# Layer 0 of a two-layer decoder trunk: memory rows split on VectorE, their load and roots earlier, attention steps in other slots

## The chip, the core and the metric

The program runs on one core of one Trainium2 chip. TensorE (PE) multiplies; VectorE (DVE), ScalarE (ACT) and GpSimd (POOL) prepare its operands and read its results out of PSUM; SyncE (SP) issues the large DMA loads. Each engine takes its instructions strictly in the order written, and waits on semaphores for the others. The metric is the device time of one execution in microseconds, lower is better.

## What is computed

Two layers over 256 tokens of width 1024, in float32. In each layer:

```python
h = rms_norm(x, norm_mix[l])
qkv = (h @ w_in[l]).reshape(B, S, 3, N_HEADS_MIX, HEAD_DIM)      # 16 heads of 64
# heads 0-3: differential attention (two softmaxes of half heads, p1 - lam * p2)
# heads 4-9: dilated mixture, heads 10-15: block attention; q and k are rms-normed and rotated
x = x + mix.reshape(B, S, MIX_WIDTH) @ w_out[l]
x = x + memory_cross_attention(rms_norm(x, norm_cross[l]), rms_norm(mem, norm_mem[l]),
                               w_mq[l], w_mkv[l], w_mo[l], qn_mem[l], kn_mem[l])
x = x + swiglu(rms_norm(x, norm_ffn[l]), w_gate_up[l], w_down[l])
```

In the memory attention, keys and values are `mem_n @ w_kv`, where `mem_n` is the normed memory of 256 rows.

## The kernel before

**Split products.** Each float32 operand is split into a rounded part and the rest. ScalarE rounds (`whi <- raw`, L660), VectorE subtracts (`wlo <- raw, whi`, L996), and TensorE adds three products: hi by hi, hi by lo, lo by hi. Activations are split in the same way (`thi`, `tlo`), and so are the columns of mem (`mhi` by ScalarE in `mem_hi`, L696; `mlo` by GpSimd in `mem_lo_part`, L550).

**Units and slots.** Weights arrive in units of 1 MB, in a ring of three buffers (unit u lies in `raw`, `whi`, `wlo` number u mod 3). Units 0 to 11 are w_in, 12 and 13 w_mkv, 14 to 17 w_out, then w_mq and w_mo. SyncE loads unit u once unit u - 3 has been both rounded and subtracted. TensorE's work in the attention stage is cut into slots g of four matmuls (`filler(g)`, the matmuls of L1674); unit u takes slots 6u to 6u + 5. In its six slots stand two token tiles t by three parts, in the order hi-hi, hi-lo, lo-hi; in layer 0, chunks c = 1 and 2 (units 2 to 5), `THIRD_PIECES` puts both hi-lo pieces (the ones that read `wlo`) last, in slots 6u + 4 and 6u + 5.

**Side work at slots.** All four engines run a loop over g, and tables say at which g each puts its side steps into its own queue. Nothing but a semaphore makes an engine wait for another; the table only fixes the order within a queue. The steps that matter here, in the order in which they depend on each other:

- ScalarE copies a finished chunk out of PSUM (`chunk_out`, L739) and squares it (`square`, L749).
- VectorE sums the squares (`reduce_squares`, L1159) and normalises keys or queries by a chain of small steps (`norm_k`, `norm_q`, tables `CHAIN_AT`; first step L1196, L1169, L1203 or L1176).
- GpSimd rotates them (`rope_k`, `rope_q_raw`, `rope_q_scaled`, L570 to L573). TensorE transposes them at `QKT_AT` (L1773), and ScalarE and VectorE copy them out (`qkT_out`: L760, L764, L769, L758, L1223).
- TensorE computes scores at `SCORES_AT` (L1799). VectorE masks them and takes the maximum at `S_AT` (`mask_max`, L1242), ScalarE takes exponentials (`exps`, L776), VectorE combines or divides (`combine`, L1251 to L1256, at `S_AT` + `COMBINE_AFTER`; `divide`, L1283 and L1285, at `N_AT`).
- TensorE transposes the probabilities at `T_AT` (L1822), ScalarE copies them (`probT_out`, L785), TensorE weighs the values at `V_AT` (L1836 to L1838, L1858); the first `weigh_v` also waits for the third `qkT_out`.
- For the memory: `mem_hi` at `MEM_HI_AT`, `mem_lo_part` on GpSimd between its rotations, the load of mem by rows into the same buffer once all four are through, ScalarE's squares of it at `MEM_SQ_AT` (L864), and VectorE's request for their roots at `MEM_ROOT_AT`; GpSimd computes the root (L526) and VectorE takes it two slots later.

Weight rounding and subtraction stand at `HI_AT` and `LO_AT`, 6(u - 2) and 6(u - 2) + 1 unless an entry says otherwise.

## Time and profile before

| | us |
|---|---|
| median of 3 runs | 682.52 |
| lowest and highest run | 681.85, 682.68 |
| the profiled execution's own time | 681.85 |
| its span, first to last instruction | 680.1 |
| TensorE busy | 671.5 |
| VectorE busy | 501.1 |
| ScalarE busy | 393.4 |
| GpSimd busy | 116.8 |

The span is the time from the first to the last instruction; 1.75 us lie around it. Busy time is the sum over an engine's instructions; idle time of an engine costs only where another engine waits for what it does late. Times of rows count from the start of the span.

### The profile page before, as it was taken

How to read it: one execution, taken by the hardware profiler on the slowest of the kernel's cores; microseconds unless marked ns; L12 is line 12 of the kernel's file. 1: busy time of each engine (PE TensorE's matmuls, PEld its weight loads, DVE VectorE, ACT ScalarE, POOL GpSimd, SP SyncE). 2: the span in 40 equal slices, each digit the busy share in tenths (PEclk: the TensorE clock that was granted, in tenths of full speed). 3: DMA queues.
4: the chain of work that ended last, by engine and by line, in shares of the span. 5: the costliest groups of instructions: out<-in, count | busy, mean ns of one | idle time of the engine just before them, and what ended most of it. 6: DMA issues, size and time to landing. Idle time of an engine off the chain costs nothing.

```text
span 680.1 us, 10599 instructions
## 1 busy us (share of the span) xinstructions
PE 671.5 (99%) x3706; PEld 559.1 (82%) x3706; DVE 501.1 (74%) x949; ACT 393.4 (58%) x641; POOL 116.8 (17%) x121
## 2 busy tenths in 40 slices
PE   8999999999999999999999999999999999999997
PEld 7878867878888888888888877778798888888886
DVE  6799887587766666666678798776877666666665
ACT  7877877477444444444475679655864444444442
POOL 3386130254000000000034230211720000000000
PEclk9999999999999999999999999999999999999999
DMA  9874641237566666666447625224267666666641
GB/s 332 299 291 155 217 137 51 91 100 240 136 196 192 195 196 192 194 190 199 166 154 244 210 74 186 93 92 108 82 201 205 193 194 190 188 186 185 186 123 62
DMA packets 121903, 117.74 MB, mean 173 GB/s; under 512 B 2832, under 2 KB 95632, under 8 KB 121744
## 3 DMA queue, kind: packets, MB, share of 16 engines
q1 hardware_dynamic: 121296, 116.27, 54.9%
q10 hardware_dynamic: 576, 1.06, 0.4%
q8 instruction: 18, 0.29, 0.2%
q14 instruction: 13, 0.11, 0.0%
HBM read 116.28 MB, written 1.05 MB: 173 GB/s over the span
## 4 chain that ended last, share of the span: by engine, by line
PE 79%; DVE 11%; ACT 6%; DMA 2%; issue 2%; SPq 0%; DVEq 0%; ACTq 0%
PE ps L2056 23%; PE ps L1674 12%; PE ps L2063 12%; PE ps L2104 6%; PE ps L2105 6%; PE ps L2106 6%; PE ps L1747 3%; DVE wlo L996 3%; DMA raw<-in_w_in 2%; PE ps L2085 2%; PE ps L1989 2%; DVE sq L1242 2%; PE ps L1564 1%; PE ps L1822 1%; PE ps L1858 1%
## 5 line engine op out<-in xcount | busy, mean ns | idle before, releaser
L996 DVE TENSOR_TENSOR wlo<-raw,whi 128x2048 fp32r<-128x2048 f32 (+1 forms) x93 | 208.3, 2257 | 41.6 <-ACT whi L660 41.2
L660 ACT ACTIVATE whi<-raw 128x2048 fp32r<-128x2048 f32 (+1 forms) x100 | 185.0, 1875 | 16.3 <-PE ps L2106 7.7
L2056 PE MATMUL ps<-both,whi 128*128 128x512 f32 x672 | 167.2, 391 | 0.0
L2056 PEld LDWEIGHTS ps<-both,whi 128*128 128x128 f32 x672 | 123.4, 188 | 23.8
L2063 PEld LDWEIGHTS ps<-both,wlo 128*128 128x128 f32 x672 | 91.7, 190 | 6.5
L2063 PE MATMUL ps<-both,wlo 128*128 128x256 f32 x672 | 94.1, 283 | 0.0
L1674 PE MATMUL ps<-whi,both 128*128 128x512 f32 x352 | 90.6, 395 | 0.4 <-ACT qkv L739 0.3
L934 ACT ACTIVATE qkv<-ps 128x512 f32<-128x512 f32 x42 | 25.1, 597 | 110.5 <-PE ps L2063 110.5
L1674 PEld LDWEIGHTS ps<-whi,both 128*128 128x128 f32 x352 | 64.7, 188 | 14.7 <-issue 1.1
L2104 PE MATMUL ps<-whi,ahi 128*128 128x512 f32 x176 | 69.2, 393 | 0.0
L2105 PE MATMUL ps<-wlo,ahi 128*128 128x512 f32 x176 | 69.0, 392 | 0.0
L2106 PE MATMUL ps<-whi,alo 128*128 128x512 f32 x176 | 68.5, 389 | 0.0
L516 POOL TENSOR_TENSOR wlo<-raw,whi 128x2048 fp32r<-128x2048 f32 x7 | 32.1, 4604 | 182.0 <-DVE wlo L1543 179.0
L1489 DVE TENSOR_TENSOR qkv<-ps,qkv 128x512 f32<-128x512 f32 x42 | 28.9, 688 | 44.7 <-ACT qkv L934 44.6
L942 ACT ACTIVATE qkv<-qkv 128x256 f32<-128x256 f32 x44 | 18.4, 418 | 66.5 <-DVE qkv L1494 66.5
L1674 PE MATMUL ps<-wlo,both 128*128 128x512 f32 x176 | 47.1, 393 | 0.0
L776 ACT ACTIVATE sq<-sq,nm 128x128 f32<-128x128 f32 x80 | 35.4, 449 | 13.2 <-DVE nm L1242 13.1
L2106 PEld LDWEIGHTS ps<-whi,alo 128*128 128x128 f32 x176 | 33.1, 188 | 7.2
L1674 PEld LDWEIGHTS ps<-wlo,both 128*128 128x128 f32 x176 | 32.7, 188 | 7.1 <-DVE wlo L996 0.3
L2104 PEld LDWEIGHTS ps<-whi,ahi 128*128 128x128 f32 x176 | 33.2, 189 | 6.0
L2105 PEld LDWEIGHTS ps<-wlo,ahi 128*128 128x128 f32 x176 | 33.2, 189 | 5.3
L1505 DVE TENSOR_TENSOR qkv<-qkv 128x256 f32<-128x256 f32 x44 | 18.7, 426 | 21.1 <-ACT qkv L942 21.0
(220 smaller groups left out, 913.5 us busy)
## 6 DMA issues: line engine op xcount, KB each, us to landing
raw<-in_w_gate_up SPq DMA_DIRECT2D x88, 512.0 KB, 5.0
raw<-in_w_down SPq DMA_DIRECT2D x22, 1024.0 KB, 5.0
raw<-in_w_in SPq DMA_DIRECT2D x20, 1024.0 KB, 5.1
raw<-in_w_out SPq DMA_DIRECT2D x8, 1024.0 KB, 5.1
raw<-in_w_mkv SPq DMA_DIRECT2D x4, 1024.0 KB, 5.3
raw<-in_w_in SPq DMA_DIRECT2D x8, 256.0 KB, 5.2
raw<-in_w_in SPq DMA_DIRECT2D x4, 512.0 KB, 8.9
raw<-in_w_mq SPq DMA_DIRECT2D x4, 512.0 KB, 3.5
```

Of the source, the lines that this page charges most:

```text
L516: pool.tensor_tensor(wlo[s][:, 0:n], raw[s][:, 0:n], whi[s][:, 0:n].bitcast(F32), ALU.subtract)\
L660: ins = act.activation(whi[s][:, cols], raw[s][:, cols], ACT.Copy)
L776: ins = act.activation(prob[n % 4][:, a:b], prob[n % 4][:, a:b], ACT.Exp, bias=nm[:, n, t:t + 1], scale=-1.0, accum_out=zs[:, n, t:t + 1])
L934: act.activation(small_gu[b], gu_banks(b, 1), ACT.Copy).then_inc(small_out.sem, 1)
L996: ins = dve.tensor_tensor(wlo[s][:, cols], raw[s][:, cols], hi, ALU.subtract)
L1489: dve.tensor_tensor(gu[b], gu_banks(b, 0), small_gu[b], ALU.add).then_inc(gu_done.sem, 1)
L1674: ins = pe.matmul(ps[:, acc, :], x_part[:, k0 + k, t * P:(t + 1) * P], w_part[s][:, 512 * k:512 * k + 512], start=first and k == 0 and par ...
L2056: pe.matmul(ps[:, bank, :], whi[s][:, a:a + P], both[:, :, k, :], start=(k == 0), stop=False)
L2063: ins = pe.matmul(ps[:, bank, 0:256], wlo[s][:, a:a + P], thi[:, k, :], start=False, stop=(k == KC - 1))
L2104: pe.matmul(acc, ahi[b][:, tok], whi[s][:, a:a + 512], start=first, stop=False)
L2105: pe.matmul(acc, ahi[b][:, tok], wlo[s][:, a:a + 512], start=False, stop=False)
L2106: ins = pe.matmul(acc, alo[b][:, tok], whi[s][:, a:a + 512], start=False, stop=last)
```

## The change

In words, all of it in layer 0:

- The subtract for mem's columns, four times 128x512, moves from GpSimd to VectorE, and stands with ScalarE's rounding at `MEM_AT` = 40, 47, 48, 49 (the rounding was at 40, 41, 42, 55).
- The load of mem by rows moves from behind unit 13 to behind unit 11 in SyncE's queue, with its wait for the four subtracts. The squares move from slot 71 to 60, the request for the roots from 75 to 65, and the root is taken at once.
- Chunk 2 (units 4 and 5) loses the order with `wlo` last. The transposes of keys 0 move from slot 36 to 32.
- `CHAIN_AT` goes from 13, 25, 37, 54 to 14, 25, 41, 53, and several roundings and subtracts of weights move: unit 4 from 13 and 14 to 12 and 13; unit 5 from 24 and 25 to 18 and 19; the subtracts of unit 6 from 26 to 25, 7 from 36 to 37, 8 from 38 to 37, 12 from 66 to 61, 13 from 70 to 67, 14 from 75 to 73.

```diff
                         load(layer, u, [(view(u, 4), w_in[:, 4 * h:4 * h + 4, cols])])
...
+                        if layer == 0 and u == MEM_AFTER:
+
+                            sp.wait_ge(m_lo.sem, 4)
+                            sp.dma_start(mem_sb[:], mem.rearrange("b (t p) d -> p (b t) d", p=P)).then_inc(s_mem.sem, 16)
                 for h in range(2):
                     load(layer, U_MKV + h, [(view(U_MKV + h, 4), w_mkv[:, 4 * h:4 * h + 4, :])])
-                if layer == 0:
-                        sp.wait_ge(m_lo.sem, 4)
-                        sp.dma_start(mem_sb[:], mem.rearrange("b (t p) d -> p (b t) d", p=P)).then_inc(s_mem.sem, 16)
...
-            def mem_lo_part(q):
-
-                pool.wait_ge(m_hi.sem, q + 1)
-                pool.tensor_tensor(two_chunks(mlo, q), two_chunks(mem_cols, q), two_chunks(mhi, q).bitcast(F32),
-                                   ALU.subtract).then_inc(m_lo.sem, 1)
...
+            def mem_lo_part(q):
+
+                dve.wait_ge(m_hi.sem, q + 1)
+                dve.tensor_tensor(two_chunks(mlo, q), two_chunks(mem_cols, q), two_chunks(mhi, q).bitcast(F32),
+                                  ALU.subtract).then_inc(m_lo.sem, 1)
...
                 for g in range(6, LAST + 1):
+                    for q in range(4):
+                        if layer == 0 and g == MEM_AT[q]:
+                            mem_lo_part(q)
...
                     if layer == 0 and g == MEM_ROOT_AT:
                         dve.wait_ge(s_memss.sem, 1)
                         ask_root(dve.tensor_scalar(nv[:, 0:T], mem_ss[:], 1.0 / D, EPS, ALU.mult, ALU.add))
+                        take_root()
+                        dve.tensor_copy(mem_r[:], ny[:, 0:T]).then_inc(s_memr.sem, 1)
...
-                    if u == 1 or layer == 0 and u in (2, 3, 4, 5):
+                    if u == 1 or layer == 0 and u in (2, 3):
...
-                    elif layer == 0 and c in (1, 2):
+                    elif layer == 0 and c == 1:
                         t, part = THIRD_PIECES[p % 6]
...
-CHAIN_AT = ((13, 25, 37, 54), (14, 26, 45, 53))
+CHAIN_AT = ((14, 25, 41, 53), (14, 26, 45, 53))
```

Where it moves instructions. TensorE, the last slots of chunk 2 (`whi1`, `wlo1` are unit 4, number 2 is unit 5; L1773 and in the changed kernel L1770 are the transposes of keys 0). Before:

```order
L1674 MATMUL ps<-whi1,both 128x512 [waits hi_done1]
L1674 MATMUL ps<-whi1,both 128x512 x7
L1674 MATMUL ps<-wlo1,both 128x512 [waits lo_done1]
...
L1674 MATMUL ps<-wlo2,both 128x512 [waits lo_done2]
L1674 MATMUL ps<-wlo2,both 128x512 x3
L1773 MATMUL ps<-ident_turn,qkv 128x128 [waits rotary_gains_loaded,roped_keys]
```

With the change:

```order
L1671 MATMUL ps<-whi1,both 128x512 [waits hi_done1]
L1671 MATMUL ps<-whi1,both 128x512 x3
L1671 MATMUL ps<-wlo1,both 128x512 [waits lo_done1]
...
L1671 MATMUL ps<-wlo2,both 128x512 [waits lo_done2]
L1671 MATMUL ps<-wlo2,both 128x512 x3
L1770 MATMUL ps<-ident_turn,qkv 128x128 [waits rotary_gains_loaded,roped_keys]
L1770 MATMUL ps<-ident_turn,qkv 128x128 x7
L1671 MATMUL ps<-whi2,both 128x512 x4
```

The first reader of `wlo1` moved from behind sixteen matmuls of unit 4 to behind four, and the transposes from behind chunk 2 to four slots before its end.

VectorE, around the first normalisation of keys (L1159 / L1154 reduce, L1196 / L1191 the first step and L1214 / L1209 the last of norm_k(0), L996 / L985 the subtract of a unit). Before:

```order
L1159 TENSOR_REDUCE g32<-sqc 128x32 [waits sqr]
L1196 TENSOR_SCALAR nv<-g32 128x2x8 [waits reduced]
...
L1214 TENSOR_TENSOR qkv<-qkv,ny 128x2x256
L996 TENSOR_TENSOR wlo1<-raw1,whi1 128x2048 [waits hi_done1]
L1159 TENSOR_REDUCE g32<-sqc 128x32 [waits sqr]
L996 TENSOR_TENSOR wlo2<-raw2,whi2 128x2048 [waits hi_done2]
```

With the change:

```order
L1154 TENSOR_REDUCE g32<-sqc 128x32 [waits sqr]
L985 TENSOR_TENSOR wlo1<-raw1,whi1 128x2048 [waits hi_done1]
L1191 TENSOR_SCALAR nv<-g32 128x2x8 [waits reduced]
...
L1209 TENSOR_TENSOR qkv<-qkv,ny 128x2x256
L985 TENSOR_TENSOR wlo2<-raw2,whi2 128x2048 [waits hi_done2]
L1154 TENSOR_REDUCE g32<-sqc 128x32 [waits sqr]
```

The subtract of unit 4 moved ahead of the normalisation, and the subtract of unit 5 ahead of the next reduce.

ScalarE, between the first exponentials and the first copy of probabilities (L739 / L728 chunk_out, L749 / L738 square, L660 / L649 rounding of a unit, L696 / L685 mem_hi, L785 / L774 probT_out). Before:

```order
L739 ACTIVATE qkv<-ps,rs 128x512 [waits used1]
L749 ACTIVATE sqc<-qkv 128x1024 [waits reduced,proj_out]
L660 ACTIVATE whi1<-raw1 128x2048 [waits used1,raw_in1]
L785 ACTIVATE probT<-ps 128x384 [waits pT_ps]
L660 ACTIVATE whi2<-raw2 128x2048 [waits used2,raw_in2]
L696 ACTIVATE mhi<-mem_sb 128x512
```

With the change:

```order
L728 ACTIVATE qkv<-ps,rs 128x512 [waits used1]
L685 ACTIVATE mhi<-mem_sb 128x512
L738 ACTIVATE sqc<-qkv 128x1024 [waits reduced,proj_out]
L649 ACTIVATE whi1<-raw1 128x2048 [waits used1,raw_in1]
L685 ACTIVATE mhi<-mem_sb 128x512
L774 ACTIVATE probT<-ps 128x384 [waits pT_ps]
```

The last `mem_hi` moved ahead of the first probT_out; on VectorE three `mem_lo_part` now stand directly ahead of combine(0):

```order
L985 TENSOR_TENSOR wlo0<-raw0,whi0 128x2048 [waits hi_done0,dve_chain]
L1041 TENSOR_TENSOR mlo<-mem_sb,mhi 128x512 [waits mem_hi] x3
L1246 RECIPROCAL lam_z<-zs 128x2 [waits probs]
L1247 SCALAR_TENSOR_TENSOR lam_z<-lam_z,neg_lam,zs 128x2 [waits dve_chain]
L1251 SCALAR_TENSOR_TENSOR sq<-sq,lam_z 128x128 [waits dve_chain]
```

Before, the subtract L996 was followed by the reciprocal L1251 of combine(0) at once.

## Rows read from the trace of the kernel before

**Rows 1.** The page, busy us of each engine with its share of the span.

```profile
PE 671.5 (99%) x3706; PEld 559.1 (82%) x3706; DVE 501.1 (74%) x949; ACT 393.4 (58%) x641; POOL 116.8 (17%) x121
```

**Rows 2.** Waits of TensorE: who for whom, total us, times, longest.

```profile
PE ps L1822 <- DVE sq L1285: 0.7, 1, 0.7
PE ps L1799 <- issue: 0.5, 1, 0.5
```

**Rows 3.** Span and mean granted clock of the core.

```profile
core 0: 680.1 us, clock 1.000
```

**Rows 4.** Timeline, TensorE: start us, us, line, operation, count.

```profile
27.86 3.79 PE L1674 MATMUL ps<-whi,both 128*128 128x512 f32 x16
...
38.77 1.04 PE L1773 MATMUL ps<-ident_turn,qkv 128*128 128x128 f32 x8
...
46.22 1.04 PE L1773 MATMUL ps<-ident_turn,qkv 128*128 128x128 f32 x8
...
59.15 0.55 PE L1822 MATMUL ps<-ident_turn,sq 128*128 128x128 f32 x3
...
76.30 0.33 PE L1836 MATMUL ps<-qkv,probT 128*128 128x64 f32 x2
...
82.05 0.50 PE L1822 MATMUL ps<-ident_turn,sq 128*128 128x128 f32 x3
```

**Rows 5.** Timeline, ScalarE, rounding of unit 4, idle before in brackets.

```profile
24.92 1.92 ACT L660 ACTIVATE whi<-raw 128x2048 fp32r<-128x2048 f32 x1 [0.38 <-DMA raw<-in_w_in]
```

**Rows 6.** Timeline, VectorE, norm_k(0) and the subtract of unit 4.

```profile
25.60 0.23 DVE L1196 TENSOR_SCALAR nv<-g 128x16 f32<-128x16 f32 x1
...
28.96 2.28 DVE L996 TENSOR_TENSOR wlo<-raw,whi 128x2048 fp32r<-128x2048 f32 x1
```

**Rows 7.** Timeline, GpSimd, first and last step of rope_k(0); two mem_lo.

```profile
29.18 2.38 POOL L570 TENSOR_TENSOR rope_keys<-qkv,tab 128x128 f32<-128x128 f32 x1 [3.38 <-DVE qkv L1214]
...
36.12 0.32 POOL L573 TENSOR_TENSOR qkv<-rope_keys 128x64 f32<-128x64 f32 x1
...
45.65 2.53 POOL L550 TENSOR_TENSOR mlo<-mem_sb,mhi 128x512 fp32r<-128x512 f32 x2
```

**Rows 8.** Timeline, VectorE, the third reduce.

```profile
42.95 1.21 DVE L1159 TENSOR_REDUCE g<-sqc 128x16 f32<-128x1024 f32 x1
```

**Rows 9.** Timeline, ScalarE, first exponential, square(3), last mem_hi.

```profile
53.15 0.40 ACT L776 ACTIVATE sq<-sq,nm 128x128 f32<-128x128 f32 x1 [1.31 <-DVE nm L1242]
...
57.38 1.06 ACT L749 ACTIVATE sqc<-qkv 128x1024 f32<-128x1024 f32 x1
...
62.32 0.62 ACT L696 ACTIVATE mhi<-mem_sb 128x512 fp32r<-128x512 f32 x1
```

**Rows 10.** Timeline, VectorE, end of combine(0).

```profile
58.19 0.75 DVE L1256 SCALAR_TENSOR_TENSOR sq<-sq,lam_z 128x128 f32<-128x128 f32 x2
```

**Rows 11.** Timeline, ScalarE, exponentials of slot 55, roundings of units 12 and 13.

```profile
65.19 0.40 ACT L776 ACTIVATE sq<-sq,nm 128x128 f32<-128x128 f32 x1 [2.24 <-DVE nm L1242]
...
70.22 2.56 ACT L662 ACTIVATE whi<-raw,first_load 128x512 fp32r<-128x512 f32 x4
...
74.33 2.57 ACT L662 ACTIVATE whi<-raw,first_load 128x512 fp32r<-128x512 f32 x4
```

**Rows 12.** Timeline, VectorE, norm_q(1); masks of slot 69; subtract of unit 13.

```profile
67.10 0.17 DVE L1176 TENSOR_SCALAR nv<-g 128x4 f32<-128x4 f32 x1
...
69.46 2.28 DVE L996 TENSOR_TENSOR wlo<-raw,whi 128x2048 fp32r<-128x2048 f32 x1
...
79.89 0.29 DVE L1242 CUSTOM_DVE_ANT_0 sq<-ps,table 128x128 f32<-128x128 f32 x1 [1.93 <-PE ps L1822]
...
82.33 2.73 DVE L998 SCALAR_TENSOR_TENSOR wlo<-raw,first_load,whi 128x512 fp32r<-128x512 f32 x4
```

**Rows 13.** DMA issues: count, KB each, us from issue to landing.

```profile
mem_sb<-in_mem SPq DMA_DIRECT2D x1, 1024.0 KB, 8.2
```

**Rows 14.** Tile mem_sb: ScalarE's squares, ns min/median/max, first and last start.

```profile
L864 ACT ACTIVATE mem_sb<-mem_sb x2: 1044/1046/1047, 84.4 to 85.4; 128x1024 f32<-128x1024 f32 x2
```

More of the change, by code:

```diff
@@ L595, in _ @@
                 rope_q_scaled(0)
-                if layer == 0:
-                    for q in range(2):
-                        mem_lo_part(q)
                 rope_k(1)
                 rope_q_raw(1)
-                if layer == 0:
-                    for q in range(2, 4):
-                        mem_lo_part(q)
                 rope_q_scaled(1)
@@ L827, in _ @@
                     for q in range(4):
-                        if layer == 0 and g == MEM_HI_AT[q]:
+                        if layer == 0 and g == MEM_AT[q]:
                             mem_hi(q)
@@ L833, in _ @@
                     for e in range(4):
-                        if g == QKT_AT[layer][e]:
+                        if g == QKT_AT[e]:
                             qkT_out(e)
@@ L1310, in _ @@
                 for g in range(6, LAST + 1):
+                    for q in range(4):
+                        if layer == 0 and g == MEM_AT[q]:
+                            mem_lo_part(q)
                     for d in range(DUOS):
@@ L1330, in _ @@
                         ask_root(dve.tensor_scalar(nv[:, 0:T], mem_ss[:], 1.0 / D, EPS, ALU.mult, ALU.add))
+                        take_root()
+                        dve.tensor_copy(mem_r[:], ny[:, 0:T]).then_inc(s_memr.sem, 1)
                     if g == SUB_AT:
                         sub_norm()
-                    if layer == 0 and g == MEM_ROOT_AT + 2:
-                        take_root()
-                        dve.tensor_copy(mem_r[:], ny[:, 0:T]).then_inc(s_memr.sem, 1)
                     for m in range(DIFF, HEADS):
@@ L1885, in _ @@
                     for e in range(4):
-                        if g == QKT_AT[layer][e]:
+                        if g == QKT_AT[e]:
                             transpose_qk(e)
@@ L2133 @@
 X_COLUMN_LOADS = ((0, (1, 2)), (1, (2, 4)), (3, (4, 6)), (5, (6, 8)))
-MEM_COLUMNS_AFTER = 7
+MEM_COLUMNS_AFTER, MEM_AFTER = 7, 11
 THIRD_PIECES = ((0, 0), (0, 1), (1, 0), (1, 1), (0, 2), (1, 2))
@@ L2138 @@
 QK_CHUNKS = (0, 1, 2, 3)
-CHAIN_AT = ((13, 25, 37, 54), (14, 26, 45, 53))
+CHAIN_AT = ((14, 25, 41, 53), (14, 26, 45, 53))
 LO_AT = [[6 * (u - 2) + 1 for u in range(3, U_MQ)] for _ in range(DEPTH)]
-LO_AT[0][7 - 3], LO_AT[0][8 - 3], LO_AT[0][9 - 3], LO_AT[0][10 - 3] = 36, 38, 46, 50
+LO_AT[0][7 - 3], LO_AT[0][9 - 3], LO_AT[0][10 - 3] = 37, 46, 50
 HI_AT = [[6 * (u - 2) for u in range(3, U_MQ)] for _ in range(DEPTH)]
 HI_AT[0][9 - 3] = 44
-HI_AT[0][4 - 3], LO_AT[0][4 - 3] = 13, 14
-HI_AT[0][5 - 3], LO_AT[0][5 - 3] = 24, 25
-LO_AT[0][6 - 3] = 26
-LO_AT[0][12 - 3], LO_AT[0][13 - 3], LO_AT[0][14 - 3] = 66, 70, 75
+HI_AT[0][4 - 3], LO_AT[0][4 - 3] = 12, 13
 QKT_DVE_AT = ((None, None, None, 71), (32, 43, None, 71))
-QKT_AT = ((36, 43, 64, 71), (32, 43, 64, 71))
+QKT_AT = (32, 43, 64, 71)
 COMBINE_AFTER = (4, 3, 4, 7)
@@ L2161 @@
 STORES = ((0, 0, 512), (0, 512, 1024), (1, 0, 512), (1, 512, 768), (1, 768, 1024))
-MEM_HI_AT = (40, 41, 42, 55)
-MEM_SQ_AT = 71
+MEM_AT = (40, 47, 48, 49)
+MEM_SQ_AT = 60
 HB_AT = (81, 81, 90)
@@ L2168 @@
 LAM_AT, LAM_EXP_AT = 38, 44
-MEM_ROOT_AT = 75
+MEM_ROOT_AT = 65
 LAST = max(FILLERS + 3 * len(OUT1_EARLY) - 1, V_AT[-1])
```

## The prediction

> **What bounds the kernel now.** I read the page first: TensorE is busy for 671.5 of 680.1 us [rows 1]. So nothing is gained by work taken off another engine; only a wait of TensorE counts. Its list of waits holds two in the changed stretch that an edit could remove, 0.7 and 0.5 us [rows 2]. The granted clock is 1.00 throughout, the 2.4 GHz level [rows 3]. Then I read TensorE's timeline of layer 0 [rows 4] as the time at which each slot g is reached: slot 24 at 27.86, slot 36 at 38.77, so a slot of four matmuls is 10.91 / 12 = 0.91 us; slot 43 at 46.22, 54 at 59.15, 69 at 76.30, slot 71's P transpose at 82.05. The reader is to see that these rows carry no idle time: TensorE has nothing to give back, and each step moved to an earlier slot must have its data there. So the question is, for each helper, when its result is ready and when TensorE now asks for it. Only layer 0 is touched.
>
> **Slots 24 to 32.** ScalarE's rounding of unit 4 ran from 24.92 to 26.84, and had waited for the DMA [rows 5]: it can't start earlier, though its slot is. VectorE's subtract, 2.28 us [rows 6], ends at 29.15. The order of the pieces now asks for wlo at slot 25, at 28.77: **0.4 us**.
> Before, VectorE made norm_k(0) first, 25.60 to 28.96 [rows 6]; now it stands behind that subtract. It ends at 29.15 + 3.36 = 32.5, and the next subtract (unit 5) at 34.8; TensorE asks for it at slot 31, at 34.2 + 0.4: **0.15 us**.
> GpSimd rotates the keys only after norm_k(0). Its chain took from 29.18 to 36.44 [rows 7], 7.3 us, of which the first operation alone took 2.38, lying over VectorE's subtract from 28.96 [rows 6]; the last, with no subtract beside it, took 0.32. VectorE's sequence behind norm_k(0) stays subtract, reduce, subtract, so I shift the whole pattern by 32.5 - 28.96 = 3.55: keys ready at 40.0. The transpose of the keys was at slot 36, 2.3 us behind GpSimd. It is now at slot 32: 27.86 + 8 x 0.91 + 0.55 = 35.7. TensorE waits **4.3 us**. Bounds: were GpSimd never held up, about 4 us less (estimate, from 2.38 against 0.32, twice), so 0.3; above, 4.8 if the DMA is late.
>
> **Slots 33 to 54.** The transposes take 0.9 with the change to and from them, so after 40.05 slot 35 ends at 44.6, slot 43 comes at 40.05 + 7.45 + 4 x 0.91 = 51.1 and slot 54 would come 12.93 later, at 64.1. VectorE meanwhile runs dry: its next step, reduce(2), needs ScalarE's copy-out and square of the chunk that slot 35 completes, so it starts at 46.3. Its queue is then: reduce 1.2 [rows 8], two subtracts 4.5 (unit 7's has moved behind the reduce), lambda 0.2, one mem_lo, norm_k(1) 3.3 (norm_k(0)'s price). A mem_lo on VectorE is a quarter of the 2.28 us subtract in size: 0.6 to 0.7. The masks start at 56.2, the first exponential at 57.0. ScalarE before: first exponential 53.15, square 57.38 [rows 9], the next rounding done 60.2. Three mem_hi of 0.6 [rows 9] are added in that queue, and the third stands **behind** square(3) and the rounding: 57.0 + 4.2 + 1.1 + 2.8 + 0.6 = 65.7. VectorE reaches mem_lo(3) some 3 us before that and waits, and combine(0) (ends 58.94 before, the row of 58.19 [rows 10]) is queued behind it: 65.7 + 0.65 + 1.1 = 67.45. TensorE's first P transpose, 0.2 us behind combine(0) before, waits from 64.1 to 67.6: **3.5 us**. Bounds: 0.2 if mem_lo(3) doesn't wait; 5.5 if norm_k(1) is as slow as the one before. The gain on the other side, GpSimd free of four mem_lo (two took 2.53 [rows 7]), shortens a queue that nobody waits for after slot 43.
>
> **The load of mem** moves ahead of unit 12's on the DMA queue and now waits for mem_lo(3) at 66.4. Queued behind it: the loads of 12, 13 and all of w_out. It took 8.2 us [rows 13], so unit 12 is in by 75; its rounding comes at 80.6. Nothing, by 5 us; were that cover gone, up to 3.
>
> **Slots 54 to 71.** norm_q(1) now runs ahead of the masks of slot 54: 67.10 to 69.46, 2.4 us [rows 12]. The first exponential came at 65.19 [rows 11], 6.25 behind combine(0); now 67.45 + 6.25 + 2.4 = 76.1, less 0 to 1 because GpSimd collides with VectorE less: 75.6. ScalarE reached unit 12 5.0 us later: 80.6. Rounding, copy of kT and probT_out took 70.22 to 74.33, and the squares of mem, two of 1.05 us [rows 14], now stand between [rows 11]: kT is out at 80.6 + 3.75 + 2.1 = 86.5. TensorE's first weighing of v (slot 69, 76.30 before) waits for kT; it comes 8.4 later, at 84.75: **1.75 us**. Bounds 0.8 and 3.
> VectorE's subtract of unit 13 stood behind two divides [rows 12]; at LO_AT 67 it stands in front of masks and divides, and needs ScalarE's rounding of 13 (2.45): 86.5 + 0.4 + 2.45 = 89.3, subtract 2.73 to 92.0, two masks and one divide 1.8 (the 2.44 us from 79.89 to 82.33 less one divide) to 93.8. TensorE's transpose at slot 71 comes 5.75 behind slot 69, at 92.35: **1.5 us**. Bounds 0 and 2.5. MEM_ROOT at 65 with its root taken on the spot is about 1 us of VectorE waiting for GpSimd; it lies before that rounding ends, hence nothing.
>
> **Given back.** The squares, root and copy of mem are gone from slots 71 to 77, and VectorE and ScalarE have caught up there: the 0.5 and 0.7 us of [rows 2] go, 1.2 in all. Behind slot 80 nothing differs.
>
> **Sum:** 0.4 + 0.15 + 4.3 + 3.5 + 1.75 + 1.5 - 1.2 = +10.4 us. On the profiled execution's own 681.85 that is 692.2; on the median of 682.52, 692.9. I say 692.6.
>
> **Rivals.** (A) *The first wait pays for the rest.* For: while TensorE stands at slot 32, the others work on. Against: the queue that matters next begins with what slot 35 completes. If ScalarE's third mem_hi doesn't hold up combine(0) and kT is in time, 0.55 + 4.3 - 1.2 to 0.55 + 4.3 remain: 686.2 to 687.4.
> (B) *The clock falls in the wait.* The trace shows 1.00 only, with no idle time of TensorE near 4 us, so it can't say. At 1.2 GHz a slot is 1.8 us; if slots 32 to 35 run so, 3.6 more: 696.2. The Trainium skill ("TensorE: Matmul & The Clock Gate", Part 1: The HAM clock gate) says that an idle array falls back to the lower level; by it this case would be the one that happens, and no row here shows it.
> (C) *The keys are in time.* If GpSimd's chain isn't held up by the subtracts, and norm_k(0) ends some 0.3 sooner, the keys stand ready at 35.7 and the wait at slot 32 doesn't arise; then the later queues move forward by as much too, only 0.55 us is lost, and with unit 4's DMA 0.4 us earlier not even that: the time is 682.5 - 1.2 to - 1.6, 680.9 to 681.3, faster. The point at which it decides is keys at 35.7 against my 40.0. Against it: 2.38 us against 0.32 in the rows.
> (D) The same with the 0.55 us lost and nothing won: 682 to 683.8, no change.
>
> **How the numbers follow.** Forecast 0.66, with its own range 689 to 695; A 0.16; B 0.11; C 0.03; D 0.04. The range of 8 in 10 takes in the forecast's case, B and the upper half of A: 686.5 to 696.5. A measurement of this kernel can tell about 0.2% (1.4 us) from no change; so faster 0.03, same 0.04, slower 0.93.
>
> **What would show it.** In the new profile: TensorE idle about 4.3 us ahead of the key transpose, released by GpSimd's last rotary operation at 40; about 3.5 us ahead of the first P transpose, released by VectorE's combine, whose queue waited for ScalarE's mhi; then 1 to 2 us ahead of the first weighing of v (released by ScalarE's kT) and of the transpose of slot 71; VectorE idle until about 46. The two waits of [rows 2] gone. A wait at slot 32 below 1 us, or a granted clock below 1.00, would make the forecast wrong; a second wait near 0 would make it A.

## The result and the profile after

The changed kernel takes 693.68 us (median of 4 runs, 692.72 to 695.4) against 682.50 for the kernel before (median of 4, 681.85 to 682.68): ratio 1.0168, 95% interval 1.0145 to 1.0192, 11.2 us slower. The forecast was 692.6. The profiled execution took 694.24 us, with a span of 692.4; before it was 680.1 [rows 3], so the traces differ by 12.3 us.

The page of the changed kernel, busy us of each engine, and the granted clock over 40 slices; they answer to [rows 1]:

```profile
PE 676.7 (98%) x3706; PEld 562.8 (81%) x3706; DVE 499.0 (72%) x953; ACT 393.4 (57%) x641; POOL 102.1 (15%) x117
...
PEclk9989899999999999999999999999999999999999
```

TensorE makes the same 3706 instructions, but its busy time grew from 671.5 to 676.7, by 5.2 us. Waits alone can't do that: matmuls took longer. Two early slices show the clock digit 8, where before it was 9 throughout. GpSimd lost 14.7 us of work, and the time gained nothing from it.

TensorE's waits in the changed kernel, answering to [rows 2]; who for whom, total us, times, longest:

```profile
PE ps L1770 <- POOL qkv L568: 4.0, 1, 4.0
PE ps L1819 <- DVE sq L1251: 3.3, 1, 3.3
PE ps L1671 <- DVE wlo L985: 1.4, 2, 1.0
...
PE ps L1819 <- DVE sq L1280: 0.5, 1, 0.5
```

The 0.7 and 0.5 us of [rows 2] are gone. New are 4.0 ahead of the key transposes, 3.3 ahead of the first P transpose, 1.4 in two waits for `wlo`, and 0.5 at slot 71. No wait for kT (ScalarE, L758) is there. Their sum is 9.2 us; less 1.2 that makes 8.0, so some 4 us of the 12.3 are not waits. Two small waits about cancel: 0.4 for another combine in the kernel before, 0.3 for ScalarE's chunk copy in the changed one.

TensorE's timeline in the changed kernel (start us, us, line, operation, count, idle before in brackets), where it answers to [rows 4]:

```profile
27.56 1.09 PE L1671 MATMUL ps<-whi,both 128*128 128x512 f32 x4
...
40.96 1.97 PE L1770 MATMUL ps<-ident_turn,qkv 128*128 128x128 f32 x8 [3.96 <-POOL qkv L568]
42.58 3.41 PE L1671 MATMUL ps<-whi,both 128*128 128x512 f32 x8
...
54.00 1.03 PE L1770 MATMUL ps<-ident_turn,qkv 128*128 128x128 f32 x8
...
70.29 0.87 PE L1819 MATMUL ps<-ident_turn,sq 128*128 128x128 f32 x3 [3.29 <-DVE sq L1251]
70.81 2.06 PE L1671 MATMUL ps<-whi,both 128*128 128x512 f32 x4
72.67 1.91 PE L1671 MATMUL ps<-wlo,both 128*128 128x512 f32 x4
74.37 1.91 PE L1671 MATMUL ps<-whi,both 128*128 128x512 f32 x4
...
89.61 0.33 PE L1833 MATMUL ps<-qkv,probT 128*128 128x64 f32 x2
...
96.03 0.55 PE L1819 MATMUL ps<-ident_turn,sq 128*128 128x128 f32 x3 [0.51 <-DVE sq L1280]
```

Read it as a list of arrivals, beside [rows 4]:

| place | before | after | later by | step | step forecast |
|---|---|---|---|---|---|
| slot 24 | 27.86 | 27.56 | -0.3 | -0.3 | 0 |
| slot 43, transposes | 46.22 | 54.00 | 7.8 | +8.1 | +4.9 |
| slot 54, P transposes | 59.15 | 70.29 | 11.1 | +3.4 | +3.5 |
| slot 69, first weighing | 76.30 | 89.61 | 13.3 | +2.2 | +1.75 |
| slot 71, P transposes | 82.05 | 96.03 | 14.0 | +0.7 | +1.5 |
| end of the span | 680.1 | 692.4 | 12.3 | -1.7 | -1.2 |

Behind the first long wait the eight transposes take 1.97 us (1.04 before), and behind the second four matmuls take 1.91 (1.07 elsewhere). The granted clock says why. Windows of the changed kernel (window, length, busy us with counts of PE, PEld, DVE, ACT and POOL, granted clock, DMA share, GB/s):

```profile
36.00:40.00 4.00, 1.00 (x4) 0.47 (x3) 3.93 (x7) 0.89 (x1) 3.84 (x6) 0.83 0.87 289
40.00:42.00 2.00, 1.04 (x5) 1.05 (x6) 1.76 (x8) 0.00 (x0) 1.86 (x7) 0.50 0.89 261
42.00:44.00 2.00, 2.00 (x8) 1.72 (x7) 0.55 (x2) 1.37 (x2) 1.84 (x5) 0.50 0.84 324
...
70.00:80.00 10.00, 9.71 (x34) 7.87 (x35) 9.62 (x36) 4.65 (x12) 1.07 (x4) 0.69 0.92 315
```

Granted 0.50 is the lower level, 1.2 GHz. From 40.96 to 46.74, where the slot behind them begins, the transposes and three slots took 5.8 us; at the full clock they need 0.9 + 3 x 0.91 = 3.6. So the first slow stretch made TensorE's work 2.2 us longer. Behind the second wait, slots at 70.81, 72.67 and 74.37 ran to 76.1, 5.3 us where three take 2.7: 2.5 us before rounding, and 0.2 in the transposes. Together that is 4.9 us of slower matmuls, nearly all of the 5.2 by which TensorE's busy time grew. What they cost the kernel is another question; the experiments answer it.

Why the keys came late, on GpSimd (L565 to L568 are the four steps of a rotation), answering to [rows 7], and VectorE's steps beside it, answering to [rows 6]:

```profile
33.69 2.37 POOL L565 TENSOR_TENSOR rope_keys<-qkv,tab 128x128 f32<-128x128 f32 x1 [3.03 <-DVE qkv L1209]
36.02 0.46 POOL L566 TENSOR_TENSOR rope_keys<-qkv,tab 128x128 f32<-128x128 f32 x1
...
36.84 2.41 POOL L568 TENSOR_TENSOR qkv<-rope_keys 128x64 f32<-128x64 f32 x1
...
40.59 0.31 POOL L568 TENSOR_TENSOR qkv<-rope_keys 128x64 f32<-128x64 f32 x1
```

```profile
33.46 2.28 DVE L985 TENSOR_TENSOR wlo<-raw,whi 128x2048 fp32r<-128x2048 f32 x1
...
36.79 2.28 DVE L985 TENSOR_TENSOR wlo<-raw,whi 128x2048 fp32r<-128x2048 f32 x1
```

Each subtract pins one GpSimd operation: 2.37 and 2.41 us where its like takes 0.46 and 0.31, and each ends 0.2 to 0.3 us behind the subtract beside it. The chain took 33.69 to 40.9, 7.2 us, as before (7.3). The Trainium skill ("GPSIMD Engine Reference", 1. Specifications) says that GpSimd shares its SBUF interfaces with VectorE and contends with VectorE instructions that have two SBUF inputs. A subtract of two SBUF tiles is one, and these rows agree.

Why combine(0) came late: VectorE and, under it, ScalarE (answering to [rows 9, 10]).

```profile
68.33 0.69 DVE L1041 TENSOR_TENSOR mlo<-mem_sb,mhi 128x512 fp32r<-128x512 f32 x1 [2.50 <-ACT mhi L685]
...
69.39 0.75 DVE L1251 SCALAR_TENSOR_TENSOR sq<-sq,lam_z 128x128 f32<-128x128 f32 x2
```

```profile
64.94 1.04 ACT L738 ACTIVATE sqc<-qkv 128x1024 f32<-128x1024 f32 x1
65.89 1.89 ACT L649 ACTIVATE whi<-raw 128x2048 fp32r<-128x2048 f32 x1
67.69 0.61 ACT L685 ACTIVATE mhi<-mem_sb 128x512 fp32r<-128x512 f32 x1
```

The last `mem_hi` stands behind square(3) and a weight rounding, mem_lo(3) waits 2.5 us for it, and combine(0), for which TensorE stands idle, is queued behind mem_lo(3).

### The profile page after: what moved, and what is told of

It is laid out like the page before. It is cut to its first block, busy times and chain, and to the rows that moved or that the text cites. A ratio compares the mean times of both kernels' runs of the same rounds, so it can differ in the third digit from the quotient of the medians.

```text
span 692.4 us, 10599 instructions
## 1 busy us (share of the span) xinstructions
PE 676.7 (98%) x3706; PEld 562.8 (81%) x3706; DVE 499.0 (72%) x953; ACT 393.4 (57%) x641; POOL 102.1 (15%) x117
## 4 chain that ended last, share of the span: by engine, by line
PE 81%; ACT 7%; DVE 6%; DMA 3%; issue 1%; POOL 1%; SPq 1%; DVEq 0%; POOLq 0%
PE ps L2053 22%; PE ps L1671 14%; PE ps L2060 12%; PE ps L2101 6%; PE ps L2102 6%; PE ps L2103 6%; PE ps L1744 3%; DMA raw<-in_w_in 3%; ACT sq L765 2%; PE ps L2082 2%; DVE wlo L985 2%; PE ps L1986 2%; PE ps L1819 2%; PE ps L1855 1%; ACT whi L651 1%; PE ps L1561 1%
## 5 line engine op out<-in xcount | busy, mean ns | idle before, releaser
L985 DVE TENSOR_TENSOR wlo<-raw,whi 128x2048 fp32r<-128x2048 f32 (+1 forms) x93 | 207.2, 2245 | 44.8 <-ACT whi L649 44.2
L649 ACT ACTIVATE whi<-raw 128x2048 fp32r<-128x2048 f32 (+1 forms) x100 | 185.0, 1875 | 15.7 <-PE ps L2103 7.7
L1671 PE MATMUL ps<-whi,both 128*128 128x512 f32 x352 | 94.1, 405 | 0.4 <-ACT qkv L728 0.3
L1671 PEld LDWEIGHTS ps<-whi,both 128*128 128x128 f32 x352 | 66.9, 194 | 15.4 <-issue 1.1
L1486 DVE TENSOR_TENSOR qkv<-ps,qkv 128x512 f32<-128x512 f32 x42 | 28.9, 688 | 44.7 <-ACT qkv L923 44.6
```

The lines of the kernel that those rows point to most:

```text
L649: ins = act.activation(whi[s][:, cols], raw[s][:, cols], ACT.Copy)
L985: ins = dve.tensor_tensor(wlo[s][:, cols], raw[s][:, cols], hi, ALU.subtract)
L1486: dve.tensor_tensor(gu[b], gu_banks(b, 0), small_gu[b], ALU.add).then_inc(gu_done.sem, 1)
L1671: ins = pe.matmul(ps[:, acc, :], x_part[:, k0 + k, t * P:(t + 1) * P], w_part[s][:, 512 * k:512 * k + 512], start=first and k == 0 and par ...
```

## Experiments

The theory: four independent things make the time, (1) a wait at slot 32 for GpSimd's keys, (2) a wait at slot 54 through mem_lo(3), (3) the slow clock behind both, (4) smaller waits at slots 69 and 71. The rivals: the first wait pays for the rest; the slow clock costs nothing net, as later waits shrink by as much; other parts of the change matter more. Each time is a median of rounds beside runs of the kernel before on the same chip: 682.30 for the first four kernels, 681.75 for the next four, 682.04 for the last two.

**TensorE kept busy in both waits.** In the changed kernel:

```diff
+                        if layer == m == 0 and g == T_AT[m]:
+                            pe.wait_ge(proj_out.sem, 6)
+                            warm_up(13, PT_BANKS[0])
                         if g == T_AT[m]:
                             transpose_p(m)
...
+                        if layer == 0 and g == QKT_AT[e] and e == 0:
+                            warm_up(16, QKT_BANKS[0][0])
                         if g == QKT_AT[e]:
                             transpose_qk(e)
```

> The changed kernel, with 16 idle products of 128x128 put in front of the key transposes of slot 32 and 13 in front of the first P transpose, into PSUM banks that these overwrite. In the changed kernel's trace TensorE waits 4.0 us and 3.3 us at these two places and the granted clock is 0.50 behind each; 14 such products took 3.35 us at the start of the kernel before, so they fill 3.7 and 3.0 us of the two waits and lengthen neither. Theory (the fall of the clock is a cost of its own, some 2.2 us behind the first wait and 2.8 behind the second): clock 1.00 throughout, both waits end when they did relative to what they wait for, and some 1.5 us come back as a wait for kT at slot 69, which the slow slots had hidden; so 693.7 - 5.0 + 1.5 = 690.2 us. Rival (the slow slots only use time that a later wait would have taken): clock 1.00, but 693 to 694 us.

691.92 us (691.46 to 692.58), ratio 1.0144 (1.0127 to 1.0161). The granted clock is 1.00, and the two waits shrink to 0.4 and 0.2, filled by matmuls whose result nobody reads (in the first wait 32 of them, 3.7 us in all; the expectation reckoned 16 products at 0.24 us, the pace of the start of the kernel, but each is two matmuls of 0.12, so 3.7 fits by luck). The arrival at slot 43 is 51.49 where the changed kernel had 54.00; the keys were ready 0.4 us earlier in this run, the rest of the 2.5 is the clock. But waits of 0.7 to 1.0 appear further on:

```profile
PE ps L1671 <- ACT qkv L728: 1.0, 2, 0.8
PE ps L1819 <- DVE sq L1280: 1.0, 1, 1.0
...
PE ps L1833 <- ACT kT L758: 0.7, 1, 0.7
```

So the slow clock costs, but of 4.9 us of slow matmuls only 1.8 (693.68 - 691.92) came back, or 2.4 by the spans of the two profiled executions (692.4 - 690.0). The two stretches differ. Rows of this run:

```profile
40.56 1.09 PE L1770 MATMUL ps<-ident_turn,qkv 128*128 128x128 f32 x8 [0.40 <-POOL qkv L568]
67.79 0.52 PE L1819 MATMUL ps<-ident_turn,sq 128*128 128x128 f32 x3 [0.18 <-DVE sq L1251]
```

From the key transposes to the first P transpose it is 27.2 us here and 29.3 (40.96 to 70.29) in the changed kernel: the first slow stretch costs its 2.1 us in full, and moves everything behind it. From the first P transpose to that of slot 71 it is 25.8 us here (67.79 to 93.55) and 25.7 (70.29 to 96.03) in the changed kernel: the second slow stretch, 2.7 us, costs nothing, since waits for ScalarE and VectorE take its place once the clock stays up. For the first stretch the theory holds, for the second the rival.

**Only the order of the last mem_hi.** In the changed kernel:

```diff
-MEM_AT = (40, 47, 48, 49)
+MEM_AT = (40, 47, 48, 55)
```

> The changed kernel, with the last mem_hi and mem_lo back at slot 55. Theory (VectorE's mem_lo(3), waiting for ScalarE behind square(3) and a rounding, holds up combine(0)): the wait of 3.3 us in front of the first P transpose shrinks to about 0.2, the clock doesn't fall behind it (2.8 us), and kT comes 2.3 us late at slot 69 instead of 0: 693.7 - 3.3 - 2.8 + 0.2 + 2.3 = 690.1 us. Rival (VectorE simply has too much to do there with three more mem_lo): the wait stays above 2 us, and the time at 693.

699.33 us (697.93 to 701.13), ratio 1.0244 (1.0222 to 1.0266): slower still, a plain miss. The wait it was meant to remove did fall, from 3.3 to 0.7, with no slow clock behind it. But a new one, behind which the clock fell as well (0.59 and 0.56 in the windows 90 to 96 and 96 to 102), is the longest in any of these traces:

```profile
PE ps L1833 <- ACT kT L758: 7.2, 1, 7.2
```

ScalarE's and SyncE's timelines of this kernel (SPq rows are loads issued) show the way:

```profile
87.23 2.56 ACT L651 ACTIVATE whi<-raw,first_load 128x512 fp32r<-128x512 f32 x4 [6.36 <-DMA raw<-in_w_mkv]
```

```profile
78.35 0.37 SPq L456 DMA_DIRECT2D mem_sb<-in_mem  x1
78.81 2.59 SPq L408 DMA_DIRECT2D raw<-in_w_mkv  x2
```

In the changed kernel:

```profile
69.05 0.37 SPq L456 DMA_DIRECT2D mem_sb<-in_mem  x1
```

mem's load waits for the last mem_lo. With that at slot 55 the load was issued at 78.35 instead of 69.05, and unit 12's load, behind it in SyncE's queue, at 78.81. Its rounding waited 6.36 us for the data, and kT, behind the rounding in ScalarE's queue, held TensorE. The prediction had put the cover of this load at 5 us; the experiment moved it 9.3 us.

**Slots 24 to 36 as before.** In the changed kernel, the order of pieces of chunk 2, the transposes and the rounding and subtract slots of units 4 to 6 go back:

```diff
-                    if u == 1 or layer == 0 and u in (2, 3):
+                    if u == 1 or layer == 0 and u in (2, 3, 4, 5):
...
-                    elif layer == 0 and c == 1:
+                    elif layer == 0 and c in (1, 2):
...
-CHAIN_AT = ((14, 25, 41, 53), (14, 26, 45, 53))
+CHAIN_AT = ((13, 25, 41, 53), (14, 26, 45, 53))
...
-HI_AT[0][4 - 3], LO_AT[0][4 - 3] = 12, 13
+HI_AT[0][4 - 3], LO_AT[0][4 - 3] = 13, 14
+HI_AT[0][5 - 3], LO_AT[0][5 - 3] = 24, 25
+LO_AT[0][6 - 3] = 26
...
-QKT_AT = (32, 43, 64, 71)
+QKT_AT = ((36, 43, 64, 71), (32, 43, 64, 71))
```

> The changed kernel, with slots 24 to 36 as before the change (wlo last in units 4 and 5, rounding and subtract of units 4, 5 and 6 at their old slots, norm_k(0) ahead of the subtract of unit 4, key transposes at slot 36). The memory part and the later table entries stay. Theory: the waits of 1.0, 0.4 and 4.0 us and the slow clock behind the last (2.2 us) go, the wait of 3.3 us in front of the first P transpose and the slow clock behind it stay, since its chain begins with the chunk that slot 35 completes: 693.7 - 7.6 = 686.1 us. Rival (the first wait pays for later ones): the wait at the P transpose grows by 2 us or more, and the time is 688 or above.

688.15 us (687.22 to 688.91), ratio 1.0082 (1.0064 to 1.0101), 5.5 us less than the changed kernel. The wait at slot 32 and the two for `wlo` are gone. The wait at slot 54 is 3.0 (3.3 in the changed kernel), so the first wait did not pay for the second. The time lies in the rival's range, 688 or above, but for another reason: the rival's sign, a wait at slot 54 longer by 2 us, is not there. The clock stayed at 1.00 behind that wait in the profiled run. Three other runs had a mean of 0.997 or 0.998 and were no slower (687.2 to 688.9 against 688.9); where in them the clock fell is not on record. A wait of 1.5 us appears at slot 43, where the changed kernel had none:

```profile
48.88 1.09 PE L1770 MATMUL ps<-ident_turn,qkv 128*128 128x128 f32 x8 [1.45 <-POOL qkv L568]
```

```profile
44.09 2.41 POOL L567 TENSOR_TENSOR qkv<-rope_queries 128x64 f32<-128x64 f32 x1
46.46 2.36 POOL L568 TENSOR_TENSOR qkv<-rope_queries 128x64 f32<-128x64 f32 x1
```

Again two rotary operations of 0.3 us are pinned, this time by the two subtracts that the change puts side by side at slot 37. Some 4 us of contention on GpSimd become 1.5 on TensorE. It is a near thing, though: the second kernel of the experiment without the memory order, below, has the same instructions up to this point, and in its profile the queries were through at 43.7, before the two subtracts began at 44.6, and no wait arose.

**Only the key transposes back at slot 36.** In the changed kernel:

```diff
-QKT_AT = (32, 43, 64, 71)
+QKT_AT = ((36, 43, 64, 71), (32, 43, 64, 71))
```

> The changed kernel, with only the key transposes of layer 0 back at slot 36. Keys are ready at 40.9 us in the changed kernel's trace; slot 36 would be reached at about 40.6. Theory: the wait of 4.0 us shrinks to about 0.3, the clock behind it stays 1.00, the two waits for wlo (1.0 and 0.4 us) stay and so does the one of 3.3 us with its slow clock; 693.7 - 3.7 - 2.2 = 687.8 us. Rival (GpSimd's late keys cost the same wherever the transposes stand): a wait of 3 us or more at slot 36, 692 to 694 us.

689.76 us (689.63 to 690.22), ratio 1.0110 (1.0093 to 1.0127). This one slot number gives 3.9 us back: the wait of 4.0 (it becomes 0.34 at slot 36) and its slow clock of 2.2, less a new 1.76 at slot 43 for GpSimd's queries, make 4.1. The expectation was 2 us too low: it counted the one wait and not the next reader of the same GpSimd queue. The wait at slot 54 is there again, with the slow clock behind it:

```profile
66.27 0.87 PE L1819 MATMUL ps<-ident_turn,sq 128*128 128x128 f32 x3 [2.96 <-DVE sq L1251]
```

From here to the P transpose of slot 71 (92.01) it is again 25.7 us, as in the changed kernel and, with a clock of 1.00, in the third experiment (64.92 to 90.67).

**The memory part alone, on the kernel before.** Subtracts on VectorE, the load behind unit 11, all weights, chains and transposes as before.

```diff
+                    for q in range(4):
+                        if layer == 0 and g == MEM_AT[q]:
+                            mem_lo_part(q)
...
-MEM_COLUMNS_AFTER = 7
+MEM_COLUMNS_AFTER, MEM_AFTER = 7, 11
...
-MEM_SQ_AT = 71
+MEM_SQ_AT = 60
...
-MEM_ROOT_AT = 75
+MEM_ROOT_AT = 65
```

> The kernel before, with only the memory part of the change: the four subtracts on VectorE at slots 40, 47, 48, 49, the load of mem behind unit 11, squares at 60, roots at 65 taken at once. All other tables as before. Theory: ScalarE's third mem_hi stands behind square(3) and the rounding, which ended at 60.2; mem_lo(3) and with it combine(0) come at about 63.5 instead of 58.9, so TensorE waits some 4 us in front of the first P transpose, and the clock may fall behind it (up to 2.8); kT late by 0 to 1.5; the waits of 0.7 and 0.5 go: 682.4 + 4.3 + 1.5 - 1.2 = 687, with a fallen clock up to 689.5. Rival (the memory part is harmless where GpSimd and VectorE no longer share the subtracts' stretch, and the loss is in the other tables): 681 to 683.

685.67 us (685.17 to 686.29), ratio 1.0053 (1.0037 to 1.0068), +3.9. One wait is new:

```profile
63.17 0.52 PE L1819 MATMUL ps<-ident_turn,sq 128*128 128x128 f32 x3 [3.00 <-DVE sq L1251]
```

No wait for kT and none at slot 71 or behind: the moved load, squares and roots cost nothing here, and 0.7 us of [rows 2] went. So the memory part has one price, the 3.0 us behind mem_lo(3) and a slow stretch behind them: the clock was 0.50 from 64 to 66, and the transposes and the three slots after the wait took 4.7 us where 3.1 are needed. From slot 36 to the end of the span the trace is 3.1 us longer than before (644.4 against 641.3).

**The change without its memory order.** In the changed kernel, last `MEM_AT` 55, load behind unit 13, squares 71, roots 75 and 77; the subtract stays on VectorE, and slots 24 to 36 stay changed. Then the same with slots 24 to 36 as before too.

```diff
-MEM_AT = (40, 47, 48, 49)
+MEM_AT = (40, 47, 48, 55)
-MEM_SQ_AT = 60
+MEM_SQ_AT = 71
-MEM_ROOT_AT = 65
+MEM_ROOT_AT = 75
```

> The changed kernel, with the last mem_hi and mem_lo at slot 55, and the load, squares and roots of mem back where they were before the change (behind unit 13, slots 71 and 75, root taken at 77); the subtracts stay on VectorE. With the last pair at 55 and the load still behind unit 11, unit 12 was issued at 78.8 and landed at 87.2, and TensorE waited 7.2 us for kT. Theory (that wait was the load of mem in front of unit 12, and nothing else): kT comes in time, the P transpose waits 0.7, the waits of 1.4 and 4.0 us before slot 33 and the slow clock stay: 682.4 + 1.4 + 4.0 + 2.2 + 0.7 - 0.4 = 690.3 us. Rival (kT is late because ScalarE's queue is too long): a wait for kT of 3 us or more, 694 or above.

> The same, and slots 24 to 36 as before the change too. What is left of the change: the four subtracts of mem on VectorE, the subtracts of units 7 and 8 both at 37 behind the reduce, norm_k(1) at 41, norm_q(1) at 53, the subtracts of units 12, 13 and 14 at 61, 67 and 73. Theory: GpSimd's rotation of the queries collides with the subtracts as it did with slots 24 to 36 undone alone (1.5 us in front of the query transposes), nothing else above 1 us: 682.4 + 1.5 + 0.7 = 684.6 us, clock 1.00. Rival (the remaining entries cost nothing): 682 to 683.

The first: 689.15 us (687.81 to 690.73), ratio 1.0099 (1.0080 to 1.0117). With the load back behind unit 13 the 7.2 us wait for kT is not there, although the last `mem_hi` is at 55 as in the second experiment. The squares (2.1 us ahead of kT) moved back too, so this run alone doesn't separate them from the load; the 6.36 us that the rounding waited for its data in the second experiment do: most of the wait was the load's place in SyncE's queue. Its four runs fall in two pairs, 687.8 and 688.1 with a mean clock of 1.00 over the run, 690.2 and 690.7 with 0.997 and 0.998. So the slow stretch behind the wait of 4.0 us does not come in every run. The profiled run is the 690.7 one; a window behind the wait, columns as above:

```profile
42.00:44.00 2.00, 2.00 (x8) 1.77 (x7) 0.64 (x2) 1.38 (x2) 1.84 (x5) 0.53 0.85 332
```

In it the transposes and three slots took 5.0 us where 3.6 are needed, so the slow stretch accounts for 1.4 of the 2.5 us between the pairs; the rest is not explained.

The second: 684.81 us (684.31 to 685.10), ratio 1.0039 (1.0024 to 1.0054). The time is what was expected, by luck: the wait of 1.5 us that was expected at slot 43 is not there. Three waits are left: 0.8 ahead of the first P transpose, 0.8 for a chunk copy, and 1.5 well behind slot 71, at a place that the theory did not have:

```profile
100.55 0.55 PE L1819 MATMUL ps<-ident_turn,sq 128*128 128x128 f32 x3 [1.52 <-DVE sq L1279]
```

**Two edits of the rest, each alone on the kernel before.**

```diff
-LO_AT[0][12 - 3], LO_AT[0][13 - 3], LO_AT[0][14 - 3] = 66, 70, 75
+LO_AT[0][12 - 3], LO_AT[0][13 - 3], LO_AT[0][14 - 3] = 61, 67, 73
```

> The kernel before with only the subtracts of units 12, 13 and 14 where the change has them (slots 61, 67, 73 for 66, 70, 75). Theory: the 1.5 us wait ahead of the P transpose of slot 71, seen where the rest of the change runs, comes from unit 13's subtract, which stands ahead of the masks and divides of slot 69 and waits for ScalarE's rounding; it appears here alone, and the waits of 0.7 and 0.5 us of before go: +1.5 - 1.2, some 682.1 against 681.8. The wait for the chunk copy (0.8) and that for combine (0.8) do not appear. Rival: the 1.5 us needs the late queues that VectorE's mem_lo and the later norm_k(1) make; then no wait over 0.5 stands at slot 71, and the time is 680.6 to 681.2.

682.84 us (681.89 to 683.99, 10 runs), ratio 1.0009 (0.9999 to 1.0019). The time is near what was expected, but the place is not:

```profile
84.01 0.55 PE L1822 MATMUL ps<-ident_turn,sq 128*128 128x128 f32 x3 [0.24 <-DVE sq L1285]
...
99.39 0.55 PE L1822 MATMUL ps<-ident_turn,sq 128*128 128x128 f32 x3 [1.55 <-DVE sq L1285]
```

Slot 71's transpose (at 84.01) waits 0.24. The 1.5 us is the old 0.7 us wait of [rows 2], grown. VectorE's row says by what: unit 14's subtract, now at slot 73, waits for ScalarE's rounding, which is still behind mem's squares at slot 71, and the divides wait behind it.

```profile
90.99 2.29 DVE L996 TENSOR_TENSOR wlo<-raw,whi 128x2048 fp32r<-128x2048 f32 x1 [1.61 <-ACT whi L660]
```

In the changed kernel the squares are gone from there, and this wait doesn't exist. So the subtract of unit 13 ahead of the divides is worth 0.2 us at slot 71 where it is moved alone: its rounding is ready in time there, as no squares stand ahead of it.

```diff
-CHAIN_AT = ((13, 25, 37, 54), (14, 26, 45, 53))
+CHAIN_AT = ((13, 25, 41, 53), (14, 26, 45, 53))
-LO_AT[0][7 - 3], LO_AT[0][8 - 3], LO_AT[0][9 - 3], LO_AT[0][10 - 3] = 36, 38, 46, 50
+LO_AT[0][7 - 3], LO_AT[0][9 - 3], LO_AT[0][10 - 3] = 37, 46, 50
```

> The kernel before with only CHAIN_AT 41 and 53 for 37 and 54, and the subtracts of units 7 and 8 both at 37 or behind (37 and 37 for 36 and 38). Theory: norm_q(1) ahead of the masks of slot 54 makes the 0.8 us wait of TensorE for ScalarE's chunk copy near 71 to 77 us, and norm_k(1) at 41 the 0.8 us ahead of the first P transpose; both appear here: 681.8 + 1.6 - 0.4 (before's wait for L1256), 683.0, unless GpSimd, which still makes mem_lo here, delays the masks further. Rival: the two waits come from mem_lo on VectorE; then neither appears and the time is 681.5 to 682.

685.22 us (684.37 to 687.27, 5 runs), ratio 1.0049 (1.0029 to 1.0069). Both waits appear, as the theory had it, 0.7 ahead of the P transpose and one for the chunk copy. But that one is 2.3 us, not 0.8, and the time is 2.2 us above the 683.0 expected:

```profile
71.98 1.19 PE L1674 MATMUL ps<-whi,both 128*128 128x512 f32 x4 [2.34 <-ACT qkv L739]
```

```profile
64.00 2.48 POOL L550 TENSOR_TENSOR mlo<-mem_sb,mhi 128x512 fp32r<-128x512 f32 x1 [0.84 <-ACT mhi L696]
```

```profile
65.25 1.25 DVE L1176 TENSOR_SCALAR nv<-g 128x4 f32<-128x4 f32 x1
```

Here GpSimd still makes mem_lo, and it delays VectorE: the first step of norm_q(1), 0.17 us in [rows 12], takes 1.25 beside it. Norm_q(1) then stands ahead of the masks and exponentials, and the chunk copy behind those. That is 1.1 of the extra 1.5 us. With mem_lo on VectorE the same edit costs 0.8. The parts of the change are not independent.

**What the kernel before had to give.** On the kernel before, the subtracts of units 13 and 14 later and the root of mem taken four slots after its request:

```diff
-LO_AT[0][12 - 3], LO_AT[0][13 - 3], LO_AT[0][14 - 3] = 66, 70, 75
+LO_AT[0][12 - 3], LO_AT[0][13 - 3], LO_AT[0][14 - 3] = 66, 73, 79
...
-                    if layer == 0 and g == MEM_ROOT_AT + 2:
+                    if layer == 0 and g == MEM_ROOT_AT + 4:
```

> The kernel before, with three table entries changed: the subtracts of units 13 and 14 at slots 73 and 79 instead of 70 and 75, and the root of mem taken at 79 instead of 77. In the changed kernel the waits of 0.7 us (a divide at slot 78) and 0.5 us (scores at slot 73) are gone. Theory: they hang on VectorE's queue in slots 70 to 78, and moving these three steps behind the divide and the copy of qT takes both away: 682.4 - 1.2 = 681.2 us. Rival (each is taken over by another wait at once): 682.0 to 682.8.

681.80 us (680.66 to 682.47, 11 runs) against 681.75 of 15 runs; ratio 0.9992 (0.9983 to 1.0001). Both waits of [rows 2] are gone from its trace, and the longest left in the changed stretch is 0.2 us.

The interval includes no change, so it is not shown to be faster. Its trace from slot 36 (39.95) to the end of the span (679.8) is 639.9 us, against 641.3 before (38.77 to 680.1), 1.5 less, as the two waits promise; it is the stretch ahead of slot 36 that was 1.2 us longer in this run (below). No version here beats the kernel before beyond doubt.

## Why the prediction was right, and where its steps missed

Of the signs that the prediction named, the two long waits, their releasers and the end of the two waits of [rows 2] came as said. Others did not: no wait ahead of the first weighing, 0.5 us at slot 71 instead of 1 to 2, VectorE idle until 49.7 instead of 46. And by one of them the forecast's own case is refuted: it would be wrong with a granted clock below 1.00, and the clock fell twice. The missing price of that fall is 2.1 us; the other errors, each under 1 us, go both ways. That the time came out 1.1 us from the forecast is therefore in part luck.

**Slots 24 to 32.** The wait at slot 32, forecast 4.3 with keys at 40.0, measured 4.0 with keys at 40.9. The mechanism held to the row: norm_k(0) behind the subtract, GpSimd's chain of 7.3 us carried over with its two pinned operations. The keys were 0.9 late, 0.4 because the subtract ended later and 0.6 because norm_k(0) itself took 3.9 us instead of 3.36; the wait didn't grow, as TensorE was late too. The term for `wlo` at slots 25 and 31 was too small, 0.55 forecast and 1.4 measured. Of that, 0.5 is unit 4's rounding, which began at 25.38 where [rows 5] has 24.92, since its DMA landed later. It also depends on how early TensorE comes: where the memory order was undone, the rounding began at 25.46, but TensorE reached slot 24 at 29.19 instead of 27.56, and these waits were 0.2 in all. Undoing one slot number gave 3.9 us, and undoing all of slots 24 to 36 gave 5.5. That is shown.

**The clock.** The forecast's own case assumed 1.00 throughout and gave the fall to rival B. It fell, twice: 4.9 us of slow matmuls in the profiled run, 2.2 where B had 3.6 for the first. This is the step that failed. The Trainium skill ("TensorE: Matmul & The Clock Gate", Part 1: The HAM clock gate) says that an idle array falls back to the lower level, and the windows above agree. It did not fall in every run: two of four runs of the sixth experiment kept 1.00. What the two falls cost, the first experiment shows: 2.1 us for the first, nothing for the second. So the sum lacked a term of some 2 us; with it, it would be 12.5, against 12.3 between the two traces. The fall behind the first wait made the matmuls 1.4 to 2.7 us longer in three profiles, not the 3.6 of four slots.

**Slot 54.** Forecast 3.5, measured 3.3 here and 3.0 in three of the experiments. The chain was the one named: ScalarE's square and rounding, the last mem_hi, mem_lo(3), combine(0). It is shown by the memory part alone (3.00) and by moving the last mem_hi to slot 55 (0.7). Norm_k(1) took 3.0 us, near the 3.3 taken.

**The load of mem.** Forecast nothing, behind a cover of 5 us; in the changed kernel it cost nothing. With the cover gone the text allowed up to 3; moved by 9.3 us it cost a wait of 7.2. The cover was real, the price beyond it was understated.

**Slots 69 and 71.** Forecast 1.75 for kT and 1.5 for the divide, 3.25 together; measured 0 and 0.5. Yet from slot 54's P transpose to slot 71's it is 25.7 us, 2.8 more than before (59.15 to 82.05 is 22.9), near the 3.25. The helpers' queues did what was forecast, each step 2 to 3 us later than written: combine(0) ends at 70.1 against 67.45, kT at 88.6 against 86.5. But TensorE came later still, at 89.6 instead of 84.75, because of the slow clock behind slot 54, and its slow matmuls stand where the forecast had waits. Without the slow slots the waits are 0.7 for kT, 1.0 at slot 71, and 0.8 for a chunk copy. The cause named for slot 71 is in the rows: the squares of mem stand ahead of the rounding of unit 13 on ScalarE, and VectorE's subtract waits for it ahead of the masks and divides.

```profile
85.14 1.05 ACT L853 ACTIVATE mem_sb<-mem_sb 128x1024 f32<-128x1024 f32 x1
...
88.87 2.57 ACT L651 ACTIVATE whi<-raw,first_load 128x512 fp32r<-128x512 f32 x4
```

```profile
91.47 2.74 DVE L987 SCALAR_TENSOR_TENSOR wlo<-raw,first_load,whi 128x512 fp32r<-128x512 f32 x4 [1.21 <-ACT whi L651]
```

It needs both edits: the subtract moved alone gives 0.24, the squares moved with the memory part alone give no wait, and both together give 1.0 in the three experiments that have them and keep TensorE on time (the first, the third and the one with slot 36). The terms were too large by 1.0 and 0.5. (86.5 and 5.75 make 92.25, not the 92.35 of the prediction; nothing hangs on it.)

**One wait that no term named.** With norm_q(1) ahead of the masks of slot 54, ScalarE's chunk copy comes late: 0.8 in five of the six experiments on the changed kernel that had the edit, 2.3 where GpSimd still makes mem_lo. In the changed kernel's own run it stood at 0.3, and with slot 36 restored at nothing; in both, TensorE had just come through slow slots. The forecast had counted the 2.4 us of norm_q(1) only toward kT.

**Given back.** Forecast 1.2, measured 1.7 behind slot 71: the 0.7 and 0.5 of [rows 2] are gone; the last 0.5 us is not explained.

**The rivals.** A (the first wait pays for the rest) falls: the slot 54 wait is 3.0 with and without the wait at slot 32. B's mechanism happened, beside the forecast's waits: its first fall came on top of them, at 2.1 us instead of 3.6, and the second in place of later waits. C and D would have needed the keys at 35.7; they came at 40.9.

## What to carry to other kernels

A full engine has no time to lend: moving a step to an earlier slot pays only if its data is there, so write down when each input is ready before moving the reader. One step put into a busy queue delays everything behind it, so ask who waits for the neighbours, and what a wait placed in the load queue holds up when its producer moves. Don't add up waits and slow stretches: where the helpers' queues set the pace, slow matmuls only fill time that would be waits, as 2.7 us did here; where TensorE alone sets it, they cost in full, as 2.1 us did.
